# Broadcasting the sample values by VectorE shuffles, and moving the key transposes of the second half, in a two-layer trunk step

## The edit

A sample's values are fetched to four partitions (0, 32, 64, 96) only, and a VectorE shuffle copies each of them to the 32 partitions of its group. The state update is put into VectorE's queue only when the model also holds ScalarE's scaled value to be done, and the scaling when it holds the shuffle to be done. The tile `vbc` is zeroed once. In B's retention each key block's DMA transposes are issued by a generator of their own, right after the rotated key block is written, instead of after the query projection (`qk_one` is the former inner function `one`).

```diff
+            def v_spread(b, p, v, x):
+                while handoff or not past(x, 5):
+                    yield 0.2
+                w = v.bitcast(F32)
+                loads['v', b, p] = P.op('dve', lambda h: h.stream_shuffle(out=w, in_=w, mask=[0] * 32), ins=[w], outs=[w])
+
             def v_load(b, p):
                 if b < nb1[0]:
-                    src = vscr[b:b + 1, 2 * p:2 * p + 2, :].rearrange("o a b -> o (a b)").to_broadcast([128, 1024])
-                    loads['v', b, p] = load(vA[p], src, ('vb', p), ins=['vscr%d' % h for h in (2 * p, 2 * p + 1)])
+                    vs, k = {p: vA[p]}, p
                 elif b < 16 and p == 1:
-                    src = vscr[b:b + 1, :, :].rearrange("o a b -> o (a b)").to_broadcast([128, 2048])
-                    loads['v', b, 0] = loads['v', b, 1] = load(vB[b % 2], src, ('vb', b % 2), ins=['vscr%d' % h for h in range(4)])
+                    vs, k = {i: vB[b % 2][:, 1024 * i:1024 * i + 1024] for i in range(2)}, b % 2
+                else:
+                    return
+                for i, v in vs.items():
+                    src = vscr[b:b + 1, 2 * i:2 * i + 2, :].rearrange("o a b -> o (a b)")
+                    x = P.dma('sp', [(v[32 * j:32 * j + 1, :], src) for j in range(4)], ins=['vscr%d' % h for h in range(2 * i, 2 * i + 2)],
+                              outs=[v], sem=('vb', k, i))
+                    sd.add(v_spread(b, i, v, x))
...
-                    while not past(loads['v', b, hd // 2], 4):
+                    while ('v', b, hd // 2) not in loads or not past(loads['v', b, hd // 2], 1.0):
                         yield 0.2
...
-                        act(kv[:, 512 * c:512 * c + 512], vv, ACT.Copy, scale=kS[:, hd, c, b:b + 1])
+                        xa = act(kv[:, 512 * c:512 * c + 512], vv, ACT.Copy, scale=kS[:, hd, c, b:b + 1])
...
-                    while handoff or out[0] < b or not past(loads[u], 8):
+                    while handoff or out[0] < b or not past(loads[u], 8) or not past(xa, 0.3):
                         yield 0.2
...
+        P.op('pool', lambda h: h.memset(vbc[:], 0.0), outs=[vbc[:]])
```

```diff
-            if hf:
-                xt = [[xpose_dma(kd(hf, h, t, 4)[:, :, c * 128:(c + 1) * 128], K[:, c, t * 128:t * 128 + 512], ('tk', c, t))
-                       for c in range(2)][-1] for t in (0, 4)]
+            while hf and (h, 4) not in xt:
+                yield 0.3
...
+        def kt_gen(h, t, x):
+            yield x
+            while h > 1 and prog['b', h - 2] < 8 or t and (h, 0) not in xt:
+                yield 0.3
+            xt[h, t] = [xpose_dma(kd(1, h, t, 4)[:, :, c * 128:(c + 1) * 128], K[:, c, t * 128:t * 128 + 512], ('tk', c, t))
+                        for c in range(2)][-1]
+
+        def keys(hf, h, wt, c0, n):
+            qk_one(wt, K, c0, n)
+            for t in (0, 4) if hf else ():
+                if c0 < t * 128 + 512 <= c0 + n:
+                    sd.add(kt_gen(h, t, rope[0]))
...
-                    one(wk[1], K, c0, n)
-                    one(wq[1], q, c0, n)
+                    keys(hf, h, wk[1], c0, n)
+                    qk_one(wq[1], q, c0, n)
```

More of the change, by code:

```diff
@@ L1142, in a_gen @@
                 prog['a', h] = t + 1
-                kdt[h, t] = xt[t // 4] if hf else None
+                kdt[h, t] = xt[h, t // 4 * 4] if hf else None
                 yield gap
@@ L1192, in build_program, with qk_one @@
         rope = [None]
+        xt = {}
+        def kt_gen(h, t, x):
[9 more added lines that the diff above has]
+                    sd.add(kt_gen(h, t, rope[0]))
+        def qk_one(wt, dst, c0, n):
+            wv = wt[:].rearrange("p (k n) -> p k n", k=8)
+            need(c0, n)
+            pa = bank(True)
+            for k in range(8):
+                mm(pa[:, 0:n], wv[:, k, 0:128], xn[:, k, c0:c0 + n], k == 0, k == 7)
+            pb = bank()
+            for k in range(8):
+                mm(pb[:, 0:n], wv[:, k, 128:256], xn[:, k, c0:c0 + n], k == 0, k == 7)
+            co = cs[:, 0, c0:c0 + n]
+            si = cs[:, 1, c0:c0 + n]
+            r = [x[:, 0:n] for x in rot]
+            tt(r[0], pa[:, 0:n], co, ALU.mult)
+            tt(r[2], pa[:, 0:n], si, ALU.mult)
+            tt(r[1], pb[:, 0:n], si, ALU.mult)
+            tt(r[3], pb[:, 0:n], co, ALU.mult)
+            held.remove(pa)
+            tt(dst[:, 0, c0:c0 + n], r[0], r[1], ALU.subtract, 'pool')
+            rope[0] = tt(dst[:, 1, c0:c0 + n], r[2], r[3], ALU.add, 'pool')
+            sd.poll()
         def qk_proj(hf, h, blocks, outer):
@@ L1196, in qk_proj @@
             wq = wget()
[L1198 to L1217, removed]
             q = Q[h % 2]
```

## The computation

```python
# samples: one token each; 4 heads, k and q of 256, v of 512
S_new = gamma * S_old + outer(k, v)        # (B, H, 256, 512), also an output
o     = q @ S_new
# prompt: the same recurrence, in chunks of 128 tokens
scores = (q @ k.T) * decay_mask
o      = scores @ v + (q @ S) * cross
S      = gamma**128 * S + (k * kdec).T @ v   # needs the keys with tokens on partitions
```

## Where the time went without the edit

| quantity | value |
|---|---|
| median time of 3 runs | 1621.87 us |
| the profiled execution: time / span of its slowest core | 1629.96 / 1628.4 us |
| spans of the 8 cores | 1611.8 to 1628.4 us |
| TensorE busy | 1562.4 us (96%) |
| VectorE / ScalarE / GpSimd busy | 764.2 / 672.4 / 363.6 us |
| moved by DMA | 259.07 MB |
| state update on VectorE, 128x1024 F32 | 1215 ns each |
| value scaled by the key on ScalarE, 128x512 | 682 ns each |

### Its profile

One profiled execution on the slowest core, in us unless ns is written; L12 is line 12 of the kernel. 1 busy time (PEld: TensorE's weight loads), 2 busy tenths in 40 slices (PEclk: granted clock), 3 DMA queues, 4 the chain that ended last, 5 costly groups with the idle time before them and its releaser, 6 DMA issues.

```text
span 1628.4 us, 28211 instructions; the slowest of 8 cores (1611.8 to 1628.4 us)
## 1 busy us (share of the span) xinstructions
PE 1562.4 (96%) x9774; PEld 892.9 (55%) x9774; DVE 764.2 (47%) x1517; ACT 672.4 (41%) x1234; POOL 363.6 (22%) x589
## 2 busy tenths in 40 slices
PE   5999999999999999999999979999899999999996
PEld 3666666655555664444454434465455546666664
DVE  4632223653746563544654623375664747322225
ACT  3410112257565834454554324436665473110122
POOL 5210000443515211110110000024423336001001
PEclk9999999999999999999999999999999999999998
DMA  9496856687796798799989987677935231213434
GB/s 219 155 197 149 179 135 140 104 147 144 157 161 131 175 228 276 208 227 201 234 268 265 227 243 239 218 160 145 188 73 101 53 85 55 100 54 96 67 53 105
DMA packets 89609, 259.07 MB, mean 159 GB/s; under 512 B 18144, under 2 KB 26592, under 8 KB 89456
## 3 DMA queue, kind: packets, MB, share of 16 engines
q0 software_dynamic: 32656, 114.57, 38.7%
q1 hardware_dynamic: 56816, 142.71, 29.2%
HBM read 254.88 MB, written 75.89 MB: 203 GB/s over the span
## 4 chain that ended last, share of the span: by engine, by line
PE 81%; DMA 7%; DVE 4%; issue 2%; ACT 2%; POOL 2%; SPq 0%; DVEq 0%; POOLq 0%; ACTq 0%
PE pm L498 69%; PE psU L498 6%; PE psS L498 5%; DMA nrs<-fb 2%; DMA hA<-sret 1%; PE pm L506 1%; DMA fb<-sret 1%; ACT on L515 1%; DMA npp<-U 1%; ACT U L515 1%; DVE U L522 1%; DMA fb<-xtok 1%; DMA snb<-U 1%; DVE rot L522 1%; POOL U L522 1%
## 5 line engine op out<-in xcount | busy, mean ns | idle before, releaser
L498 PE MATMUL pm<-xn,w 128*128 128x512 bf16 (+7 forms) x4432 | 784.3, 335 | 4.5 <-DVE rot L522 3.1
L498 PEld LDWEIGHTS pm<-xn,w 128*128 128x128 bf16 x4432 | 430.3, 98 | 327.1 <-issue 16.6
L498 PE MATMUL pm<-U,w 128*128 128x512 bf16 (+6 forms) x2326 | 403.6, 330 | 3.6 <-DVE hB L522 2.2
L498 PEld LDWEIGHTS pm<-U,w 128*128 128x128 bf16 x2326 | 224.9, 98 | 163.7 <-issue 8.5
L522 DVE TENSOR_TENSOR U<-pm,rot 128x512 bf16<-128x512 f32 (+6 forms) x208 | 122.4, 588 | 372.2 <-PE pm L498 359.0
L515 ACT ACTIVATE rot<-pm 128x512 bf16<-128x512 f32 (+6 forms) x190 | 98.6, 519 | 400.4 <-PE pm L498 400.4
L522 DVE TENSOR_TENSOR hB<-pm,hB 128x347 f32<-128x347 f32 (+4 forms) x146 | 77.1, 543 | 77.9 <-PE pm L498 77.3
L498 PE MATMUL pm<-w,xn 128*128 128x512 bf16 (+1 forms) x608 | 113.3, 346 | 0.0
L522 POOL TENSOR_TENSOR U<-rot 128x352 bf16<-128x352 f32 (+2 forms) x96 | 95.1, 1011 | 68.1 <-DVE rot L522 68.1
L522 DVE TENSOR_TENSOR hA<-pm,hA 128x512 f32<-128x512 f32 (+4 forms) x127 | 72.7, 581 | 74.7 <-PE pm L498 74.4
L522 DVE TENSOR_TENSOR rot<-pm,cs_sb 128x352 f32<-128x352 f32 (+2 forms) x164 | 76.5, 512 | 26.6 <-POOL U L522 13.7
(11 more groups left out here) (220 smaller groups left out, 1444.2 us busy)
## 6 DMA issues: line engine op xcount, KB each, us to landing
w<-c_gu POOLq DMA_DIRECT2D x54, 512.0 KB, 8.2
fb<-sret SPq DMA_DIRECT2D x38, 512.0 KB, 8.6
nrs<-fb SPq DMA_DIRECT2D x38, 512.0 KB, 8.2
w<-w_gu POOLq DMA_DIRECT2D x34, 512.0 KB, 8.7
c_gu<-w SPq DMA_DIRECT2D x22, 512.0 KB, 6.9
w<-w_d POOLq DMA_DIRECT2D x32, 352.0 KB, 5.1
w<-c_d POOLq DMA_DIRECT2D x32, 352.0 KB, 4.7
w<-w_qk POOLq DMA_DIRECT2D x16, 512.0 KB, 11.3
```

The costliest lines, as they stand in the source:

```text
L498: return P.op('pe', lambda h: h.matmul(out, lhsT=lhsT, rhs=rhs, start=start, stop=stop, skip_group_check=skip), ins=[lhsT, rhs], outs=[out ...
```

## Forecast, written ahead of the run

TensorE, busy 96% of the span, was taken as the bound. Gains of 7 us (cast wait), 3 (clock dip) and 1 (transposes), less 1 to 2 for shuffles, made about 10 us off 1621.87: 1612 us, range 1598 to 1628.

## Measured

Faster: a run takes 0.77% less time than it did.

The changed kernel takes 1611.07 us (median), the kernel before 1627.01 us in the runs beside it. The ratio is 0.9923, 95% interval 0.9903 to 0.9944: faster by 0.6 to 1.0%. By the ratio the gain is about 12.5 us (9 to 16), less than the 15.9 us between the medians.

What follows compares the result with a forecast made beforehand.

Steps and rivals of the forecast that it cites:

- the largest term: Sample phase: with shorter queues state loads land earlier, so 7 of TensorE's 8.0 us wait for ScalarE's cast go.
- The wait for the cast and the dip of the clock: Sample phase: TensorE's row sums wait less for ScalarE's cast, 7 of 8.0 us; clock dip at 960-1000 us, 3 of 3.6.
- The earlier key transposes: Key transposes issued earlier can give back only the 0.9 us that TensorE waits for them; counted as 1 us.
- 1 to 2 us to lose: VectorE's in-order queue: shuffles hold up its evictions, 1 to 2 us subtracted from the gain.
- The shuffles: Sample phase, VectorE: 32 shuffles of 512 F32 columns, about 0.6 us each, 20 us in all, off the path.
- The other side: A shuffle or update queued too early stalls VectorE behind a late load; about two more TensorE stalls, 1645 us.

## Looking back

### Why the prediction was right, and where its sum was off

Forecast were 1612 us (1598 to 1628), about 10 us off, and a change within 2%; measured were 1611.07 us and a ratio of 0.9923 (0.9903 to 0.9944), about 12.5 us. The mechanism of the largest term was right. That the total came so near is partly luck: the term for the transposes was far too small, and a gain of some 2 us in the second half was not in the sum.

**The main cause is the traffic of the broadcasts.** With only their 8 MB put back into the changed kernel, and every engine's queue left as it was, it took 1622.65 instead of 1611.07 us, and the cores spread over 11.7 instead of 2.3 us. That is their price in the new order, where VectorE stood mostly before shuffles whose broadcast hadn't landed. In the old order, 6 MB of them left out gave a ratio of 0.9956 (0.9928 to 0.9983), about 7 us. The prediction had it so: the sample stage is bound by DMA, state loads land late, and TensorE pays. The chain goes load, VectorE's update, ScalarE's cast, TensorE's row sums; evictions that come after a waiting update in VectorE's queue are held up too. In the kernel before, on the slowest core, one state load took 19.4 us to land, and these three instructions waited for it in turn (start us, us, instruction, idle us before it and what ended them):

```profile
962.84 1.22 DVE L531 SCALAR_TENSOR_TENSOR fb<-fb,psS 128x1024 f32<-128x1024 f32 x1 [9.20 <-DMA fb<-sret]
964.15 1.04 ACT L519 CAST Sbf<-fb 128x1024 bf16<-128x1024 f32 x1 [10.56 <-DVE fb L531]
965.34 0.59 PE L498 MATMUL psU<-Sbf,qm 128*16 128x512 bf16 x1 [8.01 <-ACT Sbf L519]
```

Over a core VectorE stood up to 25.4 us before state loads; with 6 MB of broadcasts left out in the old order at most 1.8 us were left.

**The wait for the cast and the dip of the clock** were put at 7 of 8.0 and 3 of 3.6 us. Both went entirely, and a second wait with them: before, TensorE also stood 2.2 us for an eviction held up on VectorE. From 880 to 1000 us it lost 10.2 us before and loses 0.4 us now, and the granted clock of 960 to 1000 us rose from 0.91 to 1.00 (3.6 us); 560 to 880 us give another 1.1 us. That is 14.5 of the 14.9 us by which the stage from A's last rotation to B's first became shorter on the slowest core. Over the eight cores this stage became 1.5 to 15.1 us shorter. The metric is the slowest core, and which core that is changes from run to run; the gain of one profiled core is therefore not the gain of the time.

**The earlier key transposes** were put at 1 us, by the 0.9 us that TensorE waited for them on one core before. This term failed in size. With the transposes alone put back the changed kernel took 1618.16 us, 7.1 us more. The wait was read where the sample stage stalled: 0.8 to 1.8 us by core in the kernel before. With the early broadcasts left out it was 1.2 to 3.3 us, in the changed kernel with the transposes put back 2.0 to 3.8 us (why it grows wasn't tested), and on most cores a dip of the clock came on top (0.94 in 60 us on the slowest core and one other, 3.6 us; 0.97 on five; none on the core that waited 2.0 us). The prediction added the clock to the first wait and forgot it at the second. In the kernel before the two gains add up within the noise: with the transposes alone moved the ratio was 0.9980 (0.9948 to 1.0013), with the broadcasts' bytes alone left out 0.9956 (0.9928 to 0.9983), with both 0.9938 (0.9906 to 0.9970). Undone one at a time in the changed kernel they cost 7.1 and 11.6 us, together more than the whole gain, so neither price is to be read as a share of it.

**The new order of the queues**, which came with the shuffles and the rule for the updates, had no term of its own but 1 to 2 us to lose, for shuffles that hold up evictions. It gave time back: from B's first to its last rotation it took 215.0 to 218.4 us in all four kernels with the old order, and 213.0 to 214.2 us in the changed kernel, also with all broadcast traffic put back into it. TensorE's waits there come to 8.8 to 11.0 us in the old order and 7.7 to 8.7 us in the new; on some cores a dip of the clock, worth 1.7 us, went too. Which part of the order did it wasn't tested; with the rule taken out of the changed kernel this stretch took 213.6 to 215.3 us.

**The shuffles** were put at 0.6 us each, 20 us in all, and off the path. They took 0.73 us; VectorE's busy time rose by 22.6 us, from 764.2 to 786.8 us. Off the path is right as far as the waits show: in the sample stage TensorE has no wait over 0.5 us left on the slowest core. The table of performance modes in the Trainium skill ("VectorE: DVE Perf Modes", the perf-mode tier table) gives a shuffle the single rate whatever the type, about 2400 ns for 2048 elements; a quarter of that would be an estimate of 600 ns for these 512, and the trace has 711 to 744 ns, which decides.

**The other side**, a shuffle or an update queued too early, was named at 1645 us. It didn't happen in the change, but the danger is real: with the condition on ScalarE's value taken out of the changed kernel it took 1621.47 us (ratio 0.9960, 0.9932 to 0.9989), with 7 us more on every core between A's last and B's first rotation; there VectorE stood 2.7 us before a late update, and TensorE 3.1 us for norms that came after it in VectorE's queue. And where the shuffles had to wait for real broadcasts, VectorE stood 40.1 us before them on the slowest core.

Open: with the early broadcasts' bytes out and the transposes moved in the old order the kernel took 1615.01 us, 4 us more than the changed one. Of these, 1 to 4 us lie between B's first and last rotation and are the new order. Whether the 1 to 2 us in the sample stage are the order too, or the four late broadcasts left in that kernel, wasn't separated. Nor was it tested why a core that lost much in the sample stage is quicker behind it.

### What to carry to other kernels

A broadcast by DMA writes every copy through the queues that everything else needs (here 8 of 259 MB); where those are full, fetch one row for each group of 32 partitions and let an engine with room make the copies. When the cores of one program end at different times, look for the stage in which they part: here it named the stage before any experiment did. A small wait behind a large one is no bound on what removing it is worth (here 0.9 us on one core, and 7.1 us once the large one was gone): price it again with the large one gone, and add the clock that the stall costs.

### What the runs showed of the hardware

- An in-place shuffle of 128x512 F32 on VectorE takes 711 to 744 ns, its mask load 14 ns; one row in each group of 32 partitions is enough for a broadcast to all 128.
- A DMA transpose of keys landed in 2.4 us at best in the changed kernel and in 13.9 us at worst with the transposes put back. Issued one projection earlier, they had a median of 2.8 instead of 8.6 us on the same core.
- Short waits of TensorE came with a dip of the granted clock that cost up to as much again: waits of 2.9 to 3.8 us with a clock of 0.94 or 0.97 over 60 us (3.6 or 1.8 us), while the core that waited 2.0 us kept 1.00.
